# Output projection and MLP: the PSUM slot is released by its last reader, and the sample columns join the residual once per slice

**Trace summary.** How to read it: one execution, slowest core, us unless ns; L and a number is a source line. 1 busy time by engine, 2 the same in 40 slices (tenths; PEclk the granted TensorE clock), 3 DMA queues, 4 the chain that set the end, 5 groups by cost and what they waited for, 6 DMA issues and landing times.

```text
span 2829.3 us, 34403 instructions
## 1 busy us (share of the span) xinstructions
PE 2403.2 (85%) x12940; PEld 2041.7 (72%) x12940; DVE 1664.3 (59%) x2334; ACT 478.5 (17%) x638; POOL 900.2 (32%) x713
## 2 busy tenths in 40 slices
PE   6979799999999767756899876579699999999997
PEld 4449549999999666633455443378699999999997
DVE  1055354899999957777777356542744443544445
ACT  3011240111023332211223221101110101001011
POOL 0033104333332143433232000432445453444542
PEclk9999769999999888968899868679899999999999
DMA  6641202322222133322121122551001011010101
GB/s 213 208 134 35 63 1 67 101 93 97 89 82 91 53 90 89 74 56 45 26 42 27 46 86 77 148 141 44 15 31 60 30 44 44 30 59 30 56 19 76
DMA packets 226716, 198.87 MB, mean 70 GB/s; under 512 B 24331, under 2 KB 211851, under 8 KB 226492
## 3 DMA queue, kind: packets, MB, share of 16 engines
q1 hardware_dynamic: 196186, 152.65, 18.9%
q10 hardware_dynamic: 30454, 45.31, 4.4%
HBM read 156.92 MB, written 41.13 MB: 70 GB/s over the span
## 4 chain that ended last, share of the span: by engine, by line
PE 35%; DVE 15%; issue 5%; ACT 1%; ACTq 1%; POOL 0%; DMA 0%; DVEq 0%; POOLq 0%
PE pj L231 25%; PE px L1292 2%; DVE region L1367 2%; DVE sP L836 1%; DVE M L1949 1%; DVE m8b L835 1%; PE pj L1489 1%; DVE cst L1341 1%; PE pj L1259 1%; PE pj L1278 1%; PE pj L1279 1%; PE pj L1282 1%; PE pj L1508 1%; DVE OC L403 1%; DVE u_lo L1942 1%
## 5 line engine op out<-in xcount | busy, mean ns | idle before, releaser
L231 PE MATMUL pj<-act_hi,whi 128*128 128x344 f32 x1344 | 431.9, 321 | 3.7 <-POOL wlo L214 2.3
L231 PE MATMUL pj<-act_hi,wlo 128*128 128x344 f32 x1344 | 430.9, 321 | 0.0
L231 PE MATMUL pj<-act_lo,whi 128*128 128x344 f32 x1344 | 430.7, 320 | 0.0
L206 POOL CAST whi<-raw 128x512 fp32r<-128x512 f32 (+2 forms) x108 | 76.4, 730 | 746.5 <-PE pj L231 573.1
L231 PE MATMUL pj<-ahi,whi 128*128 128x344 f32 x912 | 295.7, 324 | 19.9 <-DVEq L1951 12.7
L231 PE MATMUL pj<-ahi,wlo 128*128 128x344 f32 x912 | 293.2, 321 | 0.0
L231 PE MATMUL pj<-alo,whi 128*128 128x344 f32 x912 | 292.9, 321 | 0.0
L231 PE MATMUL pj<-u_hi,d_hi 128*128 128x344 f32 x768 | 253.3, 330 | 34.0 <-DVEq L1951 31.4
L231 PEld LDWEIGHTS pj<-act_hi,whi 128*128 128x128 f32 x1344 | 254.0, 189 | 4.8 <-issue 4.8
L231 PEld LDWEIGHTS pj<-act_hi,wlo 128*128 128x128 f32 x1344 | 253.9, 189 | 0.0
L231 PEld LDWEIGHTS pj<-act_lo,whi 128*128 128x128 f32 x1344 | 253.5, 189 | 0.0
(11 more groups left out here) (353 smaller groups left out, 4528.2 us busy)
## 6 DMA issues: line engine op xcount, KB each, us to landing
raw<-in_w_ada SPq DMA_DIRECT2D x24, 1024.0 KB, 5.2
raw<-in_w_in SPq DMA_DIRECT2D x40, 512.0 KB, 5.0
raw<-in_w_up SPq DMA_DIRECT2D x16, 1024.0 KB, 5.4
raw<-in_w_down SPq DMA_DIRECT2D x16, 1024.0 KB, 4.8
scr_g<-O ACTq DMA_DIRECT2D x16, 516.0 KB, 2.6
scr_c<-E ACTq DMA_DIRECT2D x16, 516.0 KB, 2.6
raw<-in_w_in SPq DMA_DIRECT2D x8, 1024.0 KB, 5.0
xb<-scr_c SPq DMA_DIRECT2D x8, 1024.0 KB, 6.0
```

Source lines behind the costliest of these rows:

```text
L206: ins = pool.tensor_copy(whi[:, hs, 0:kt, c0:c1], a)
L231: ins = pe.matmul(pj[:, hs, n, 0:W3], w[:, hs, k], a[:, k, c], start=(k == 0 and m == 0), stop=(k == kt - 1 and m == 2))
```

**Timings so far.**

| | before |
|---|---|
| time, median of 3 (lowest to highest) | 2832.65 us (2830.58 to 2834.18) |
| the profiled execution: its own time, its span | 2831.14 us, 2829.3 us |
| busy over the span: TensorE, VectorE, ScalarE, GpSimd | 85%, 59%, 17%, 32% |
| from 2500 to 2600 us (MLP): TensorE, VectorE, GpSimd busy, granted clock | 94.02, 43.91, 45.80 us, 0.98 |
| from 2408 to 2414.3 us (in a slice): TensorE busy, granted clock | 4.20 us, 0.73 |
| from 2414.3 to 2429 us (in the same slice): TensorE busy, granted clock | 14.70 us, 1.00 |
| from 2429 to 2435 us (into the next up block): TensorE busy, granted clock | 5.08 us, 1.00 |
| MLP: VectorE idle before the squares, waiting for ScalarE | 283.3 us in 28 waits, the longest 10.6 us |

**Reference program.**

```python
x = x + gt1 * (merged @ w_out)
h2 = rmsnorm(x, norm2_w) * (1.0 + sc2) + sh2
x = x + gt2 * (jnp.square(jax.nn.relu(h2 @ w_up)) @ w_down)
```

**Modification.** The semaphore `s_evd` is incremented by the last of the three instructions that read the slot, the sample columns' multiplication, and the semaphore `s_add` is gone. `tmp8` now has room for 8 blocks times two slices, and one addition of 128x64 elements per slice (and one for the output projection) replaces eight of 128x8. Whoever needs the finished residual waits for `s_x2`, which that addition increments.

```diff
--- before.py
+++ after.py
@@ -357,13 +357,13 @@
         with ExitStack() as C:
             ahi = sb("ahi", [P, KT, TT], F32R, C)
             RC = sb("RC", [P, TT], F32, C)
-            tmp8 = sb("tmp8", [P, 2, NB], F32, C)
+            tmp8 = sb("tmp8", [P, 2, KT, NB], F32, C)
             zero = sb("zero", [P, P], F32, C)[:]
             d_hi = sb("d_hi", [P, 2, 2, P], F32R, C)
             rt9 = sb("rt9", [P, 3, 16], F32, C)
             OC = sb("OC", [P, 2, TT], F32, C)
             wrow = sb("wrow", [P, D], F32, C)
-            sb("room", [P, REGION + TT + off(NT) // 2 + 2 * KT * NB - (KT * TT + TT + 2 * NB + P + 4 * P + 3 * 16 + 2 * TT + D)], F32, C)
+            sb("room", [P, REGION + TT + off(NT) // 2 + 2 * KT * NB - (KT * TT + TT + 2 * KT * NB + P + 4 * P + 3 * 16 + 2 * TT + D)], F32, C)
             sb("keep_M", [P, KT, TT], F32, C)
             alo = sb("alo", [P, KT, TT], F32R, C)
             u_hi = sb("u_hi", [P, 2, 2, TT], F32R, C)
@@ -1867,7 +1867,7 @@
             pe.wait_ge(s_ev, B_OUT + 2)
             slices(pe, step, None)
             down(lambda per, c: (FS - 1) * per + c, 1, B_MLP + 2, last=True)
-            pe.wait_ge(s_evd, KT + KT * FS)
+            pe.wait_ge(s_x2, FS + 1)
 
             for t in range(NT + 1):
                 w = P if t < NT else NB
@@ -1880,7 +1880,7 @@
         def act_mlp(act, link):
             act.wait_ge(SS["m"], 1)
             act.activation(ahi[:, :, T:TT], M[:, :, T:TT], ACT.Copy).then_inc(s_mh, 1)
-            act.wait_ge(s_x2, KT)
+            act.wait_ge(s_x2, 1)
             norm_squares(act, x2T, OC, 1)
             norm_root(act, RC[:], 1)
             norm_hi(act, OC, ahi, 1)
@@ -1906,14 +1906,18 @@
                 act.wait_ge(s_fn, t + 1)
                 act.activation(rt9[0:w, 1, t:t + 1], rt9[0:w, 0, t:t + 1], ACT.Sqrt, bias=eps[0:w], scale=1.0 / D).then_inc(s_rt, 1)
 
-        def add_gated(dve, slot, m, gate):
+        def add_gated(dve, m, e, gate):
 
             x, g = x2T[:, m], modT[:, gate + m, 8:9]
             a = x[:, 0:2 * W3].rearrange("p (a b) -> p a b", a=2)
             end = W3 - NB
-            dve.scalar_tensor_tensor(a, prod[slot][:, 0:2], g, a, ALU.mult, ALU.add).then_inc(s_add, 1)
-            dve.scalar_tensor_tensor(x[:, 2 * W3:T], prod[slot][:, 2, 0:end], g, x[:, 2 * W3:T], ALU.mult, ALU.add).then_inc(s_add, 1)
-            dve.tensor_tensor(tmp8[:, slot], prod[slot][:, 2, end:W3], modT[:, gate + m, 0:8], ALU.mult).then_inc(s_add, 1)
+            dve.scalar_tensor_tensor(a, prod[m % 2][:, 0:2], g, a, ALU.mult, ALU.add)
+            dve.scalar_tensor_tensor(x[:, 2 * W3:T], prod[m % 2][:, 2, 0:end], g, x[:, 2 * W3:T], ALU.mult, ALU.add)
+            dve.tensor_tensor(tmp8[:, e, m], prod[m % 2][:, 2, end:W3], modT[:, gate + m, 0:8], ALU.mult).then_inc(s_evd, 1)
+
+        def add_sample(dve, e):
+
+            dve.tensor_tensor(x2T[:, :, T:TT], x2T[:, :, T:TT], tmp8[:, e], ALU.add).then_inc(s_x2, 1)
 
         def dve_mlp(dve, link):
             dve.wait_ge(SS["m"], 1)
@@ -1924,11 +1928,10 @@
                 if m == 2:
                     dve.wait_ge(s_cst, 32)
                 dve.wait_ge(s_mm, B_OUT + m + 1)
-                add_gated(dve, m % 2, m, 16)
-                dve.wait_ge(s_add, 3 * m + 3)
-                dve.tensor_tensor(x2T[:, m, T:TT], x2T[:, m, T:TT], tmp8[:, m % 2], ALU.add).then_inc(s_x2, 1)
-                dve.sem_inc(s_evd, 1)
-            dve.wait_ge(s_x2, KT)
+                add_gated(dve, m, 0, 16)
+            dve.wait_ge(s_evd, KT)
+            add_sample(dve, 0)
+            dve.wait_ge(s_x2, 1)
             dve.wait_ge(s_rt, 2)
             link(dve.reciprocal(RC[:], RC[:]))
             norm_apply(dve, link, x2T, RC[:], OC, par[:, 56:64], 24 // 8, 32 // 8, 1)
@@ -1941,18 +1944,18 @@
                     dve.wait_ge(s_uh, at(2, 2 * e + b + 1))
                     dve.tensor_tensor(u_lo[:, s, b], OC[:, b], u_hi[:, s, b].bitcast(F32), ALU.subtract).then_inc(s_ul, 1)
 
-            def down(at, block):
+            def down(at, s, block):
                 for m in range(KT):
                     dve.wait_ge(s_mm, at(10, block + m + 1))
-                    add_gated(dve, m % 2, m, 40)
-                    dve.wait_ge(s_add, at(3 * KT, 3 * KT + 3 * m + 3))
-                    dve.tensor_tensor(x2T[:, m, T:TT], x2T[:, m, T:TT], tmp8[:, m % 2], ALU.add).then_inc(s_x2, 1)
-                    dve.wait_ge(s_x2, at(KT, KT + m + 1))
-                    dve.sem_inc(s_evd, 1)
+                    add_gated(dve, m, s, 40)
+                dve.wait_ge(s_evd, at(KT, 2 * KT))
+                add_sample(dve, s)
 
             up(lambda per, c: c, 0, 0)
-            slices(dve, lambda at, s: (up(at, 1 - s, 1), down(at, B_MLP + 4)), None)
-            down(lambda per, c: (FS - 1) * per + c, B_MLP + 2)
+            slices(dve, lambda at, s: (up(at, 1 - s, 1), dve.wait_ge(s_x2, at(1, 1)), down(at, s, B_MLP + 4)), None)
+            dve.wait_ge(s_x2, FS)
+            down(lambda per, c: (FS - 1) * per + c, 1, B_MLP + 2)
+            dve.wait_ge(s_x2, FS + 1)
             dve.wait_ge(s_par, 16 * N_PAR + 16)
             for t in range(NT + 1):
                 w = P if t < NT else NB
@@ -1963,7 +1966,7 @@
                 dve.scalar_tensor_tensor(OC[0:w, t % 2, 0:D], pjf[t % 2][0:w, 0:D], rt9[0:w, 2, t:t + 1], wrow[0:w],
                                          ALU.mult, ALU.mult).then_inc(s_ye, 1)
 
-        s_x2, s_add, s_sq2, s_fn, s_evd = (sem(n) for n in ("s_x2", "s_add", "s_sq2", "s_fn", "s_evd"))
+        s_x2, s_sq2, s_fn, s_evd = (sem(n) for n in ("s_x2", "s_sq2", "s_fn", "s_evd"))
 
         block = ctx.enter_context(nc.Block())
```

**Predicted.** TensorE was taken to set the pace in the MLP, idling 44.1 us in 29 waits for the slot release. Sum: 2832.65 - 10 (first waits) - 5 (clock) = 2818 us, range 2807 to 2826 us.

**Effect.** Run time went down by 0.93%.

The kernel after takes 2804.35 us (median of 4 runs, 2799.92 to 2808.71), the kernel before took 2832.24 us in 4 runs: a ratio of 0.9907, with a 95% interval from 0.9887 to 0.9927.

What follows compares the result with a forecast made beforehand.

Steps and rivals of the forecast that it cites:

- 0.69 us off the first wait: Before each slice's third down block, release on the last read starts TensorE 0.69 us sooner, times 15 = 10 us.
- about eight slices in which the clock falls: After the first wait matmuls slow at first, losing 1.7 us; about 14 us lost over the MLP, so near eight slices.
- the second wait: Before the next up block: GpSimd's up-weights split ends as late, so an earlier slot gains nothing; 0.92 us a slice stays.
- the wide addition: One 128x64 addition per slice after VectorE's last block, where VectorE idles some 9 us, so it costs nothing.
- that add's 0.67 us: Before the third down block, VectorE adds eight sample columns for 0.67 us between its last slot read and the release.
- a third of the 14 us back, 5 us: Clock lost after the MLP's first waits: with the wait at 1.4 us, a third of 14 us returns, 5 us.

**Why the prediction was wrong.**

**The cause.** The kernel is faster because TensorE's first wait in each MLP slice shrank from 2.10 to 1.34 us, which saves the wait's 0.76 us in every slice and, in about every second one, the clock that fell after it. Over the loop, 727.4 us before and 703.9 us after, that is 10.6 us of waiting in fourteen slices and 12.2 us of clock, eight falls of 1.53 us each; some 0.6 us are in neither. It was shown from both sides: the kernel before with nothing but the first of the eight releases moved ahead of its small add has a loop of 705.4 us, and the kernel after with that release held back by 0.69 us has one of 726.6 us.

**What held.** The forecast took 0.69 us off the first wait, times fifteen, 10 us; it was 0.76 us, since TensorE started 0.05 us after the last read and not 0.12 us. It counted about eight slices in which the clock falls, and 1.7 us for each; the trace before shows eight, of 1.53 us. It said that an earlier slot gains nothing at the second wait, since GpSimd's split of the up weights ends as late: the wait stayed at 0.9 us, now with GpSimd named as its releaser (12.8 us in 14 waits), though the slot is free 2.2 us ahead of TensorE's start. It gave the wide addition no cost: it takes 1.5 us on average, in the slices in VectorE's idle time. Before, an add of 0.17 us took 2.08 us while GpSimd ran and ended 0.02 us after it, so it was held by GpSimd rather than working. The Trainium skill, "SBUF — State Buffer", section "SBUF: two separate sides", says that a VectorE instruction with two SBUF inputs and a GpSimd instruction that reads SBUF share one pair of ports, and that whoever starts first keeps it for the whole instruction; the trace agrees, with that 2.08 us, which began 0.32 us after GpSimd's split.

**What it did not see: the first add was held too.** The forecast took that add's 0.67 us as it stood. In the kernel before, the first small add takes 0.66 to 0.67 us in all fifteen slices, against 0.17 us alone, and ends 0.02 us after one of GpSimd's splits of the down weights. In the slice in which the add ran from 2409.53 to 2410.19 us, that split ran to 2410.17 us:

```profile
2409.45 0.72 POOL L1818 TENSOR_TENSOR d_lo<-raw,d_hi 128x256 fp32r<-128x256 f32 x1
```

In the kernel before with only the first release moved ahead of this add, the add began 0.1 us later against the split, took 0.56 us and again ended 0.02 us after it. So some 0.5 us of the 0.76 us was time in which GpSimd held the add, and 0.17 us was work.

**What failed: "a third of the 14 us back, 5 us".** The forecast put the clock that is lost after the first waits at 14 us over the MLP and counted a third of it back. This term of the sum was mis-sized. The whole of the clock loss came back, 12.2 us in place of 5: after waits of 1.31 to 1.34 us the clock fell in none of 14 slices, and the granted clock from 2055 to 2695 us rose from 0.98 to 1.00. The forecast saw falls after 2.1 us and none after 0.9 us and took a third of the loss back for a wait between them. Other lengths of the first wait show how steep it is: none of 14 at 1.40 us (the kernel before with only the first release moved), five of 14 at 1.72 to 1.75 us and eight of 14 at 2.05 to 2.08 us (the kernel after with that release held back). With 12 in place of 5 the sum is 2832.65 - 10 - 12 = 2811 us, inside the range of 2807 to 2826 us.

The slow stretch is TensorE's lower level: in one of them, from 2411 to 2414 us in the kernel before, the granted clock is 0.50, and matmuls of 344 columns start 0.287 us apart, 344 / 0.287 = 1.2 GHz. The Trainium skill, "TensorE: Matmul & The Clock Gate", Part 1, says that the gate knows two levels, 1.2 and 2.4 GHz, and that activity releases the throttle; the trace agrees as to the levels (at the upper one, with a granted clock of 1.00, 344 columns start 0.157 us apart, which would be 2.2 GHz, a little under 2.4).

**The rest, some 4 us, is not explained by the change.** The profiled run after was 4.8 us ahead before its first changed instruction (1860.1 us against 1864.9 us at the same line of ScalarE). Three more kernels have the same instructions up to there and were profiled: the kernel before with only the first release moved came to that line at 1864.8 us, the kernel after with the release held back by 0.69 us and by 0.35 us at 1867.2 and 1861.8 us. So this part scatters by 7 us from run to run, and the 4.8 us are within that. Whether a little of it belongs to the change was not tried. Without these 4 us the time would have been some 2808 us, inside the range though the clock's term was too small. If they are scatter, it was chance that took the time over the edge of the range.

**Open.** Which of the waits of 1.7 to 2.1 us the clock falls after, and which it survives, is not settled; each count is from one profiled run. The length alone does not decide: in the kernel before and in the kernel held by 0.69 us eight of fourteen waits of nearly one length were followed by a fall and six were not, and in most of the loop the falls came in every second slice.

**What to carry to other kernels.**

Release a buffer at its last read: the bookkeeping behind the read can be held by another engine for far longer than it works, here 0.67 and 2.08 us for 0.17 us of work. Where two waits look alike, look for a second releaser that ends just as late; an earlier release gains only where there is none. And where TensorE's rows are slower after a wait than before it, price the wait with its slow stretch: here 0.76 us less of waiting gave back more time in clock than in waiting.

**What the runs showed of the hardware.**

- A wait of TensorE of only 1.75 us can cost it the clock: after five of seven such waits 11 or 12 matmuls ran at 1.2 GHz. After the seven waits of 1.72 us in the same kernel, after the 28 of 1.31 to 1.41 us in two others, and after the waits of 0.9 us in all the kernels' loops, none did.
- The fall need not come at once: after a wait of 2.05 us the next matmuls ran at the upper level, and the slow ones began 1.5 us after the restart.
- An addition on VectorE with both inputs in SBUF, 0.17 us alone, took 0.67 and 2.08 us beside splits of GpSimd that had begun before it, and ended 0.02 us after them. The read of the slot just before it, with one input in PSUM, took 0.15 us beside the same 2.38 us split.
